# Key and query tiles dealt into the steps of the latent attention of the streams, in a two-layer streaming encoder

## What was changed

In the last step of each four, the fourth part of the fourth query block (its last two k-tiles) goes between the turn and the values of the last stream; before, it stood ahead of the turn. In that step ACT copies the turn out before it splits weights and copies the query block. In the meta step two key tiles each go behind scores, turn and values, six in all. The heads take tiles 6 to 13 (of the 16 of `B_K` and `B_K` + 1), and the last two follow. DVE makes the low part of the prompt's outputs after head 0 and no longer after head 7.

```diff
@@ tensor
+                        if k == 4:
+                            query_part(i, 3, 3)
                         if k < 4:
                             query_part(i, k, 1)
                             e.wait_ge(cs["keys"], l * STREAMS + i * 4 + k + 1)
...
                         if k:
                             latent_values(step - 1, k - 1, True)
-                        if k < 4:
+                        if k < 3:
                             query_part(i, k, 3)
+
+                def key_tiles(x0, x1):
+                    for x in range(x0, x1):
+                        j, k = divmod(x, KD)
+                        if k == 0:
+                            block_ready(l, B_K + j, 0)
+                        slot = (B_K + j) % 2
+                        last = product(slot, k, KD, hn_hi, hn_lo)
+                        if k == KD - 1:
+                            last.then_inc(block_done[slot], 1)
+
                 step = l * (STREAMS + 1) + STREAMS
                 latent_scores(step, PAST, PAST + META)
+                key_tiles(0, 2)
                 latent_turn(step, False)
+                key_tiles(2, 4)
                 latent_values(step, 3, False)
+                key_tiles(4, 6)
                 e.wait_ge(cs["out_done"], (l + 1) * (STREAMS + 1))
...
-                slot = block_ready(l, B_K, 0)
                 for h in range(H):
...
                     last.then_inc(olat_mm, 1)
-                    last = product(slot, h, KD, hn_hi, hn_lo)
-                last.then_inc(block_done[slot], 1)
+                    key_tiles(h + 6, h + 7)
...
-                project(l, B_K + 1, 0, KD, hn_hi, hn_lo)
+                key_tiles(H + 6, 2 * KD)
                 tile_turned(0, 0)
@@ scalar
+                        if k == 4:
+                            latent_turned(step - 1, k - 1, True)
                         if k:
                             split(l, B_Q + k + 1, i * 2)
                             query(i, k - 1)
+                        if 0 < k < 4:
                             latent_turned(step - 1, k - 1, True)
@@ vector
                     last.then_inc(ob_new, 1)
-                e.wait_ge(ob_hi_done, l + 1)
-                e.sem_inc(past_wait, 1)
-                tt(ob_lo[:, :, META:NEW], obT[:], ob_hi[:, :, META:NEW].bitcast(F32), ALU.subtract).then_inc(ob_done, 1)
+                    if h == 0:
+                        e.wait_ge(ob_hi_done, l + 1)
+                        e.sem_inc(past_wait, 1)
+                        tt(ob_lo[:, :, META:NEW], obT[:], ob_hi[:, :, META:NEW].bitcast(F32), ALU.subtract).then_inc(ob_done, 1)
```

## What the kernel has to compute

```python
hn = rms_norm(h, norm_mix_g)
z = jnp.einsum("bld,dn->bln", hn, w_in)
qa, ka, va, cq, dkv, ga, gb = jnp.split(z, IN_SPLITS, axis=-1)
...
ckv_all = jnp.concatenate([past_ckv, ckv], axis=1)
kr_all = jnp.concatenate([past_kr, kr], axis=1)
kv_up = jnp.einsum("bkr,rhe->bkhe", ckv_all, w_b_ukv)
ob = mla_attention(q_nope, q_pe, kv_up[..., :NOPE_B], kr_all, kv_up[..., NOPE_B:], q_pos, k_pos)
ob = jnp.einsum("blc,cd->bld", ob.reshape(b, L, H_B * V_B), w_b_br)
```

## Baseline

| | |
|---|---|
| median of three runs | 2813.51 us |
| profiled execution | 2812.43 us, its span 2810.9 us |
| PE busy | 2643.0 us (94% of the span) |
| DVE busy | 1434.2 us (51%) |
| ACT busy | 933.1 us (33%) |
| TensorE clock granted, mean | 0.959 of full speed |
| streams, second four to first turn of keys, layer 0 | about 334 to 413 us |
| the same, layer 1 | about 1713 to 1792 us |

### One profiled run, no edit

The page is one execution under the profiler, slowest core; times in us unless marked ns, Lnnn a source line. Parts: engine busy times, 40 slices in busy tenths (PEclk is TensorE's granted clock), DMA queues, the critical chain, the costliest instruction groups (busy, mean ns, idle before and its releaser), DMA issues.

```text
span 2810.9 us, 51823 instructions
## 1 busy us (share of the span) xinstructions
PE 2643.0 (94%) x17276; PEld 2464.7 (88%) x17276; DVE 1434.2 (51%) x2546; ACT 933.1 (33%) x2064; POOL 218.3 (8%) x604
## 2 busy tenths in 40 slices
PE   6999989999999999999988999999999999999997
PEld 5877879877899999999888678898778989999997
DVE  5646221246555663746648442213565557457375
ACT  3325323346512332212233342233564133122122
POOL 3100100100000110101001001001000001011010
PEclk8989989999999999999989899999999999999998
DMA  4231214531222222222123112246112222222222
GB/s 128 51 76 38 67 36 124 161 102 55 55 87 73 68 68 75 74 68 72 57 72 70 42 46 62 64 125 188 45 45 78 90 65 70 73 73 63 77 65 81
DMA packets 381726, 212.83 MB, mean 76 GB/s; under 512 B 66982, under 2 KB 369308, under 8 KB 381554
## 3 DMA queue, kind: packets, MB, share of 16 engines
q1 hardware_dynamic: 354434, 191.59, 24.2%
q10 hardware_dynamic: 22528, 10.75, 1.2%
q0 software_dynamic: 4592, 8.35, 1.0%
HBM read 189.55 MB, written 23.25 MB: 76 GB/s over the span
## 4 chain that ended last, share of the span: by engine, by line
PE 85%; DVE 5%; issue 4%; ACT 2%; DVEq 2%; ACTq 0%; DMA 0%; SPq 0%
PE ps L661 23%; PE ps L665 22%; PE ps L662 22%; PE ps L824 2%; PE ps L851 2%; DVE w_lo L1812 1%; PE ps L747 1%; PE ps L716 1%; PE ps L849 1%; PE ps L719 1%; ACT w_hi L1343 1%; PE ps L773 1%; PE ps L959 1%; PE tp L1102 1%; PE ps L971 1%
## 5 line engine op out<-in xcount | busy, mean ns | idle before, releaser
L661 PE MATMUL ps<-hn_hi,w_hi 128*128 128x328 f32 x2848 | 902.4, 323 | 12.6 <-DVE ob_lo L2139 5.2
L662 PE MATMUL ps<-hn_lo,w_hi 128*128 128x328 f32 x2848 | 879.9, 314 | 0.0
L665 PE MATMUL ps<-hn_hi,w_lo 128*128 128x328 f32 x2848 | 664.7, 315 | 0.0
L1812 DVE TENSOR_TENSOR w_lo<-w_raw,w_hi 128x1024 fp32r<-128x1024 f32 x300 | 367.0, 1223 | 482.0 <-ACT w_hi L1343 478.5
L1343 ACT ACTIVATE w_hi<-w_raw 128x1024 fp32r<-128x1024 f32 x300 | 316.6, 1057 | 849.1 <-PE ps L665 627.4
L661 PEld LDWEIGHTS ps<-hn_hi,w_hi 128*128 128x128 f32 x2848 | 540.7, 190 | 27.7 <-issue 24.2
L662 PEld LDWEIGHTS ps<-hn_lo,w_hi 128*128 128x128 f32 x2848 | 541.9, 190 | 0.2
L665 PEld LDWEIGHTS ps<-hn_hi,w_lo 128*128 128x128 f32 x2848 | 487.2, 190 | 0.0
L661 PE MATMUL ps<-s_hi,w_hi 128*128 128x328 f32 x704 | 220.6, 320 | 18.5 <-DVE w_lo L1812 14.0
L662 PE MATMUL ps<-s_lo,w_hi 128*128 128x328 f32 x704 | 220.3, 318 | 0.0
L665 PE MATMUL ps<-s_hi,w_lo 128*128 128x328 f32 x704 | 166.8, 319 | 0.0
(11 more groups left out here) (343 smaller groups left out, 3921.1 us busy)
## 6 DMA issues: line engine op xcount, KB each, us to landing
w_raw<-in_w_in SPq DMA_DIRECT2D x98, 512.0 KB
w_raw<-in_w_up SPq DMA_DIRECT2D x88, 512.0 KB
w_raw<-in_w_down SPq DMA_DIRECT2D x32, 512.0 KB
out<-tok_out ACTq DMA_DIRECT2D x32, 256.0 KB, 2.3
k_past<-in_cache_a_k SPq DMA_DIRECT2D x16, 512.0 KB, 5.7
v_past<-in_cache_a_v SPq DMA_DIRECT2D x16, 512.0 KB, 3.8
w_raw<-in_w_a_br SPq DMA_DIRECT2D x16, 512.0 KB
w_raw<-in_w_out SPq DMA_DIRECT2D x16, 512.0 KB
```

The source lines that it names most:

```text
L661: mm(dst[:, c, :], w_hi[:, slot, k, :], x_hi[:, k, cols], start=(k == 0), stop=False)
L662: mm(dst[:, c, :], w_hi[:, slot, k, :], x_lo[:, k, cols], start=False, stop=False)
L665: last = mm(dst[:, c, :], w_lo[:, slot, k, :], x_hi[:, k, cols], start=False, stop=(k == nk - 1))
L1812: tt(w_lo[:, slot], w_raw[:, slot], w_hi[:, slot].bitcast(F32), ALU.subtract).then_inc(w_split[slot], 1)
```

## Forecast, written ahead of the run

PE, busy 94% of the span, was taken as the bound, so time is saved only where it idles or runs at the lower clock. Gains 1.3 + 4.3 + 13.5 + 11.8 = 30.9 us from 2812.4 gave 2782 us, range 2771 to 2797.

## On the chip

New time over old: 0.9881, so faster.

The changed kernel takes **2778.6 us** (median of 4 runs, 2775.68 to 2780.13) against 2811.44 us for the kernel before in the same sitting (4 runs, 2807.63 to 2817.71): ratio 0.9881, interval [0.9867, 0.9894]. That is 32.8 us less; the forecast was 2782 us.

What follows compares the result with a forecast made beforehand.

Steps and rivals of the forecast that it cites:

- Part 1: Last step of the first four streams: 8.4 us in both layers, gaining 1.3 us in layer 0 and 4.3 in layer 1.
- the forecast's branch: Layer 1's first four: if 0.9 us of wait leaves the clock up, gain 4.3 us; if not, 1.2.
- Part 2: Third stream's values in the second four to first key turn: 27.3 us, gaining 13.5 in layer 0, 11.8 in layer 1.
- (a): Meta step's turn: PE still waits 0.3 us, until DVE and ACT have the softmax ready.
- (b): After the meta step's turn and values: two tiles, 1.8 us of cover each, hide the ACT and DVE copies; no wait.
- (c): `ob_lo` moved behind head 0: DVE catches up by head 3; PE waits 0.2 us after the last head instead of 2.6.
- (e): Low part of B_K+2's weights, due sooner after head 7: ready at some 398.8, with 0.7 us of cover.
- (d): First two key tiles in the meta step: block B_K is already split, so they can start.
- the four places: The two edited stretches, first and second four, in each of two layers: predicted gains sum to 30.9 us.
- the first one: Clock falls again at one to three of four remaining short-wait sites: 3 to 16 us lost, 2785 to 2798; chance 0.15.
- DVE was not late: Rival: `ob_lo` delays head 3 or B_K+2's weights come late, up to 2.3 us a layer, 2783 to 2787; chance 0.12.
- The slower rival: Dealt stretch of small matmuls and two-tile groups runs at 1.2 GHz: +23 us, 2836 us; chance 0.03.

Runs made afterwards that it cites:

- the doubled low part: Changed kernel, but DVE forms the low part of the prompt's outputs twice behind head 0: 2784.43 us, against 2777.02 for the changed kernel.
- undoing the low part: Changed kernel with only the low part of the prompt's outputs put back behind head 7: 2784.75 us, 7.7 us slower than the changed kernel.
- the unused tiles: Kernel before, order kept, with tiles nobody reads formed in waits behind each four's last turn and in the meta step: 2799.31 us, ratio 0.9949.
- the low part alone: Kernel before with one edit, DVE making the low part of the prompt's outputs behind head 0: 2803.49 us, ratio 0.9969.
- the key tiles alone: Kernel before with only the six key tiles dealt into the meta step and the remaining tiles shifted: 2801.37 us, ratio 0.9964.
- the turn first: Kernel before with only the last stream's turn ahead of the query block's fourth part, and ACT copying that turn first: 2798.72 us, ratio 0.9951.
- the short waits filled too: Changed kernel with DVE's fourth-stream maximum ahead of its weight split and meta-step key tiles dealt three, two, one: 2777.53 us.

## Review

### Why the prediction was right

**Part 1.** The new wait ahead of the turn was put at 0.9 us and measured 0.83 and 0.76; no wait is left ahead of the values, which start behind the two tiles (332.65). The step became 8.12 and 8.03 us against 8.4, so the gain was 1.55 + 4.7 instead of 1.3 + 4.3 us. The larger half of it is layer 1's clock, which stayed up (1.00 over 1694 to 1724), as the forecast's branch had it. That the profile before had lost it in just one layer is luck, though: the experiments' profiles show the same wait losing 1.6 to 3.1 us in both layers, or in the other one (last section), and read from another execution this part could have come out anywhere between 2 x 1.3 = 2.6 and 2 x 4.3 = 8.6 us instead of 5.6.

**Part 2.** 27.11 and 27.12 us against 27.3. Of the waits: (a) the meta turn waits 0.50 and 0.49 us (0.3 predicted); PE got there at 377.65, 0.6 earlier than thought, half of it because the meta scores, put at 1.2 us, took 375.57 - 374.71 = 0.86; the softmax came earlier too. (b) No wait before the values or the heads: held. (c), (e) rest on DVE, whose timeline is:

```profile
384.37 2.27 DVE L2157 TENSOR_TENSOR ob_lo<-obT,ob_hi 128x2048 fp32r<-128x2048 f32 x1
387.13 0.39 DVE L2152 TENSOR_TENSOR ob_lo<-ps,ob_hi 64x128 fp32r<-64x128 f32 x2
...
397.04 1.22 DVE L1829 TENSOR_TENSOR w_lo<-w_raw,w_hi 128x1024 fp32r<-128x1024 f32 x1
```

Head 1's outputs end at 387.13 + 0.39 = 387.52 and head 3 starts at 387.98: a margin of 0.46 us where 0.4 was worked out, which the doubled low part confirms from the other side. The low part of B_K+2's weights ends at 397.04 + 1.22 = 398.26, and PE's first tile of that block comes at 399.15: 0.9 us of cover where 0.7 was predicted. The 0.2 us of wait after the last head didn't come. (d) The early tiles start where they should.

**The sum** was 1.0 us short in the four places, mostly in part 1 (0.65 us). The 2.1 us elsewhere were not predicted; they lie within what executions of one kernel differ by (4.5 us among the four of the changed kernel; the rest of the kernel, outside the four places, took 2681.0 us before and 2679.0 after). The two kernels' medians differ by 32.8 us against 30.9.

**Rivals.** The clock stayed up at the short waits that remain, so the first one didn't come; doubling and undoing the low part show that a wait of 2.0 to 2.4 us in the same stretch does bring it about, in some layers. DVE was not late; its price was put at up to 2.3 us a layer. With the low part doubled, the way from the third stream's values to the first turn of keys takes 29.78 and 31.28 us against 27.75 and 27.76: 2.0 us in layer 0, but 3.5 in layer 1, where the clock fell behind the wait. That is 5.5 of the 7.4 us; the rest lies within what executions differ by. The slower rival turned on whether pairs of tiles between small matmuls run at 1.2 GHz: all of 371.5 to 398.5 is at 1.00. The Trainium skill, "TensorE: Matmul & The Clock Gate", section "A second HAM failure mode: psum-queue depth-cycling", describes a kernel whose clock swings because TensorE idles briefly between groups of matmuls in changing banks; here the groups change banks, the clock stays at 1.00 over a stretch with one idle time of 0.50 us, and the trace does not show it. No run here tests idle times that come often.

What the prediction left open was how much of the gain is clock and how much idle time. By the first lines of the profile's page it is about half and half (16.5 and 17.5 us in one execution, 21.4 and 15.6 in the other), and the unused tiles show the clock's half by itself.

### What to carry to other kernels

Where PE is busy for 94% of the time, price a wait by the work that runs at the lower clock behind it, too: here that was about as much as the waits. Deal independent tiles into the short steps of a chain (score, softmax, turn, value), so that each copy on another engine lies behind a tile or two, and put the engine's copy that PE needs next ahead of work that is due a step later. Whether a clock that has fallen is worth mending is tested cheaply by unused tiles in the wait; here they paid where PE itself was the bound and still at full clock, not where another engine set the pace or where PE was slow already.

### What was not expected of the hardware

The same wait of 2.15 us ahead of the values of stream 4 was followed by a granted clock of 1.00 in layer 0 and 0.90 in layer 1 of the kernel before, while layer 0 showed 0.90 with the low part alone and 0.89 with the key tiles alone, where that wait had not changed. So whether one such wait brings the clock down differs from place to place and between executions, and a single profile can't price it; waits of 0.5 to 0.83 us did not bring it down in any of the stretches shown.

The kept profiles hold this wait unchanged six times (the kernel before, the low part alone, the key tiles alone; two layers each). By the second measure of a first four the way takes 22.8 us twice, 24.4 once and 25.9 three times: four of six waits were followed by a loss of 1.6 to 3.1 us. In the other nine profiles, where tiles fill the wait (18 times), no such loss is seen: 22.8 us both times with the unused tiles behind the turn, 21.0 to 21.3 with the turn first, 20.4 with the short waits filled too. What decides between loss and no loss for an unfilled wait was not settled.
